# Gathering four items' 16 leftover keys into one tile before they are transposed

## The edit

The 16 leftover keys of the four items of a group are written by POOL (normalised as it writes) into four strips of one tile `few`, and transposed once. ACT copies the four strips of the result to the diagonal blocks of a zeroed 128x512 tile `few_t`, which multiplies a tile of values laid out in the same strips (`v_p`, spread by DVE). The other keys take one transpose of 128 keys an item, or two. The uses of the two PSUM banks change with it: four items of the first query tile or of four streams fill one use (was two items, or two uses for the group), a pair of items of the second tile fills one (was one item), and the gathered tile is a use of its own right behind the group.

```diff
 def turn_uses(a):
 
     at, k = [], 0
-    for n, (kind, _, what) in enumerate(ITEMS[a]):
-        if kind == "meta" or (kind == "prompt" and what[0]):
-            at.append((k, 0, True))
-            k += 1
-        else:
-            h = (n - (LAST[a][GROUP_OF[a][n]] - 3)) % 2
-            at.append((k, h, h == 1))
-            k += h
+    for its in GROUPS[a]:
+        kind, _, what = its[0]
+        for s in range(len(its)):
+            if kind == "meta":
+                at.append((k, 0, True, None))
+                k += 1
+            elif kind == "prompt" and what[0]:
+                at.append((k, 256 * (s % 2), s % 2 == 1, k + 1 if s == 3 else None))
+                k += (0, 1, 0, 2)[s]
+            else:
+                at.append((k, 128 * s, s == 3, k + 1 if s == 3 else None))
+                k += (0, 0, 0, 2)[s]
     return at, k
 
 
 USE, N_USE = zip(*[turn_uses(a) for a in range(2)])
 UB = [0, N_USE[0]]
+
+
+def slot_of(a, n):
+    g = GROUP_OF[a][n]
+    return n - (LAST[a][g] - len(GROUPS[a][g]) + 1)
+
+
+SLOT_COL = (0, 256, 128, 384)
...
+        few = [sb(f"few{n}", [128, 128]) for n in range(2)]
...
+            def zeros_of_turned(a):
+
+                pool.wait_ge(wsum_done, NB * (a + 1))
+                pool.memset(few_t[0][:], 0.0)
+                pool.memset(few_t[1][:], 0.0).then_inc(zeroed, 1)
+
+            def few_keys(a):
+
+                for n, (kind, gp, _) in enumerate(ITEMS[a]):
+                    g, s = GROUP_OF[a][n], slot_of(a, n)
+                    if kind == "meta":
+                        continue
+                    pool.wait_ge(rinv_ready, IB[a] + n + 1)
+                    if fours(a, g) >= 2:
+                        pool.wait_ge(tr_done, uses_upto(a, fourth(a, fours(a, g) - 2)))
+                    c, b8 = (0 if kind == "prompt" else PAST), n % 8
+                    pool.tensor_scalar(few[fours(a, g) % 2][:, 32 * s:32 * s + 16], lg[n % NL][:, c:c + 16], rinv[:, b8:b8 + 1], None,
+                                       ALU.mult).then_inc(few_ready, 1)
...
+                    pe.wait_ge(v_spread, 2 * (a + 1))
+                    for n in range(5):
                         for ch in range(2):
                             col = 256 * (n % 2) + 128 * ch
-                            mm = pe.transpose(bank[5 + n // 2][:, col:col + 128], v_f[:, ch, c:c + 128], ident)
+                            if n < 2:
+                                src = v_f[:, ch, META + 128 * n:META + 128 * n + 128]
+                            else:
+                                src = v_p[:, ch, 4 * (n - 2):4 * (n - 2) + 4, :].rearrange("p b k -> p (b k)")
+                            mm = pe.transpose(bank[5 + n // 2][:, col:col + 128], src, ident)
...
                 def turn(n):
-                    k, h, ends = USE[a][n]
-                    if h == 0:
+                    k, col, ends, small = USE[a][n]
+                    g, s = GROUP_OF[a][n], slot_of(a, n)
+                    if col == 0:
                         if k >= 2:
                             pe.wait_ge(pt_copied, UB[a] + k - 1)
                         else:
                             pe.wait_ge(scores_copied, a + 1)
                             pe.wait_ge(vt_ready, a + 1)
                     pe.wait_ge(pn_ready, IB[a] + n + 1)
-                    for i, (c, _) in enumerate(turned(ITEMS[a][n])):
-                        col = 256 * h + 128 * i
-                        mm = pe.transpose(bank[4 + k % 2][:, col:col + 128], lg[n % NL][:, c:c + 128], ident)
+                    for i, c in enumerate(turned(ITEMS[a][n])):
+                        mm = pe.transpose(bank[4 + k % 2][:, col + 128 * i:col + 128 * i + 128], lg[n % NL][:, c:c + 128], ident)
                     if ends:
                         mm.then_inc(tr_done, 1)
+                    if small is not None:
+
+                        if small >= 2:
+                            pe.wait_ge(pt_copied, UB[a] + small - 1)
+                        else:
+                            pe.wait_ge(vt_ready, a + 1)
+                        pe.wait_ge(few_ready, FB[a] + 4 * fours(a, g) + 4)
+                        pe.transpose(bank[4 + small % 2][:, 0:128], few[fours(a, g) % 2][:], ident).then_inc(tr_done, 1)
 
                 def values(g):
                     kind, gp, what = GROUPS[a][g][0]
@@ -913,23 +981,25 @@
                         pe.wait_ge(o_ready, OB[a] + og - 1)
                     ps = bank[6 + og % 2]
                     if kind == "prompt":
-                        tiles = turned(GROUPS[a][g][0])
+                        tiles = [0, 1, 2] if what[0] else [0, 2]
                         col = 128 * what[2]
-                        for i, (_, vt) in enumerate(tiles):
+                        for i in tiles:
 
                             for gi in range(2):
                                 v = 64 * (2 * gp + gi)
-                                mm = pe.matmul(ps[64 * gi:64 * gi + 64, col:col + 256], v_tok[:, vt, v:v + 64],
-                                               p[:, i, 256 * gi:256 * gi + 256], start=(i == 0), stop=(i == len(tiles) - 1))
+                                src = p[:, i, 256 * gi:256 * gi + 256] if i < 2 else few_t[g % 2][:, 256 * gi:256 * gi + 256]
+                                mm = pe.matmul(ps[64 * gi:64 * gi + 64, col:col + 256], v_tok[:, i, v:v + 64], src,
+                                               start=(i == 0), stop=(i == 2))
                     elif kind == "sample":
                         pe.wait_ge(in_bias, 96 * (a + 1))
                         for n, (_, _, b) in enumerate(GROUPS[a][g]):
-                            cols = slice(128 * n, 128 * n + 128)
+                            cols = slice(SLOT_COL[n], SLOT_COL[n] + 128)
                             v = slice(128 * gp, 128 * gp + 128)
-                            pe.matmul(ps[:, cols], v_c[:, b, v], p[:, 0, cols], start=True, stop=False)
-                            mm = pe.matmul(ps[:, cols], v_tok[:, 4, v], p[:, 1, cols], start=False, stop=True)
+                            if n == 0:
+                                pe.matmul(ps[:], v_tok[:, 3 + b // 4, v], few_t[g % 2][:], start=True, stop=False)
+                            mm = pe.matmul(ps[:, cols], v_c[:, b, v], p[:, 0, cols], start=False, stop=(n == 3))
...
                 def copies(n):
 
-                    k, h, _ = USE[a][n]
+                    k, col, _, small = USE[a][n]
                     kind, gp, what = ITEMS[a][n]
                     g = GROUP_OF[a][n]
-                    slot = n - (LAST[a][g] - len(GROUPS[a][g]) + 1)
                     p, ps = pt[gp][g % 2], bank[4 + k % 2]
                     act.wait_ge(tr_done, UB[a] + k + 1)
                     if g >= 2:
                         act.wait_ge(pv_done, GB[a] + g - 1)
-                    if gp:
-                        act.wait_ge(unit_used, u0 + 17)
+                    act.wait_ge(zeroed, ZEROED * (a + 1))
                     if kind == "prompt":
                         t, gi, r = what
-                        view = p[:].rearrange("p i (g r q) -> p g i r q", g=2, r=2)
+                        view = p[:].rearrange("p i (g r q) -> p g r i q", g=2, r=2)
                         if t:
-                            nc.scalar.activation(view[:, gi, :, r % 2, :], ps[:, 0:384].rearrange("p (i q) -> p i q", i=3),
+                            nc.scalar.activation(view[:, :, r % 2, 0:2, :], ps[:].rearrange("p (g i q) -> p g i q", g=2, i=2),
                                                  ACT.Copy).then_inc(pt_copied, 1)
                         else:
-                            nc.scalar.activation(view[:, :, 0:2, r % 2, :], ps[:].rearrange("p (g i q) -> p g i q", g=2, i=2),
+                            nc.scalar.activation(view[:, :, :, 0, :], ps[:].rearrange("p (r g q) -> p g r q", g=2, r=2),
                                                  ACT.Copy).then_inc(pt_copied, 1)
                     elif kind == "sample":
-                        c = 128 * (slot - 1)
-                        two = ps[:].rearrange("p (b i q) -> p i b q", b=2, i=2)
-                        nc.scalar.activation(p[:, 0, c:c + 256].rearrange("p (b q) -> p b q", b=2), two[:, 0], ACT.Copy)
-                        for s in range(2):
-                            b = what - 1 + s
-                            ins = nc.scalar.activation(p[:, 1, c + 128 * s:c + 128 * s + 128], two[:, 1, s], ACT.Copy,
-                                                       scale=cst[:, C_BSEL + b:C_BSEL + b + 1])
-                        ins.then_inc(pt_copied, 1)
+                        nc.scalar.activation(p[:, 0, :].rearrange("p (b1 b2 q) -> p b2 b1 q", b1=2, b2=2),
+                                             ps[:].rearrange("p (b2 b1 q) -> p b2 b1 q", b1=2, b2=2), ACT.Copy).then_inc(pt_copied, 1)
                     else:
                         nc.scalar.activation(p[0:META, 0, 0:128], ps[0:META, 0:128], ACT.Copy).then_inc(pt_copied, 1)
```

(98 more changed lines are left out.)

## The program it belongs to

```python
# per block of queries; the indexer chose idx, ok masks what is not admitted
logits = jnp.einsum('qgrd,qkgd->qgrk', qg, kg).astype(jnp.float32) * HEAD_DIM ** -0.5
bias = rel_table[rel_bucket(k_pos[idx] - qp[:, None])]
logits = logits + bias.reshape(nq, n_sel, N_KV_HEADS, GROUP).transpose(0, 2, 3, 1).astype(jnp.float32)
logits = jnp.where(ok[:, None, None, :], logits, NEG_INF)
p = jax.nn.softmax(logits, axis=-1).astype(vg.dtype)
return jnp.einsum('qgrk,qkgd->qgrd', p, vg).reshape(nq, N_HEADS * HEAD_DIM)
```

## Baseline

| What the page says | Value |
|---|---|
| profiled execution, its time | 1799.41 us |
| span of the core | 1797.6 us |
| PE busy | 1773.3 us (99%) |
| DVE busy | 1068.2 us (59%) |
| ACT busy | 715.7 us (40%) |
| POOL busy | 223.6 us (12%) |
| PE's share of the chain that ended last | 90% |
| DVE's split of a weight unit, `w_lo` (L1308), mean of one | 1288 ns |

### One profiled run, no edit

How to read it: one execution, slowest core, us unless ns; L and a number is a source line. 1 busy time by engine, 2 the same in 40 slices (tenths; PEclk the granted TensorE clock), 3 DMA queues, 4 the chain that set the end, 5 groups by cost and what they waited for, 6 DMA issues and landing times.

```text
span 1797.6 us, 27817 instructions
## 1 busy us (share of the span) xinstructions
PE 1773.3 (99%) x10014; PEld 1736.3 (97%) x10014; DVE 1068.2 (59%) x1848; ACT 715.7 (40%) x1139; POOL 223.6 (12%) x266
## 2 busy tenths in 40 slices
PE   9999999999999999999999999999999999999997
PEld 8988999999999999999999999999999889999997
DVE  7976855544587755554476655554458756555533
ACT  5366433333368433333222343333323554333331
POOL 5000300001235400001100200000140004000010
PEclk9999999999999999999999999999999999999998
DMA  8311333333333433334433333333454113433341
GB/s 304 121 36 60 111 123 122 123 119 128 122 111 106 132 129 118 124 114 136 139 117 117 119 118 125 121 124 120 136 187 161 48 48 95 133 132 118 129 141 59
DMA packets 63844, 216.96 MB, mean 121 GB/s; under 512 B 7153, under 2 KB 8769, under 8 KB 63521
## 3 DMA queue, kind: packets, MB, share of 16 engines
q1 hardware_dynamic: 59520, 202.25, 34.1%
q0 software_dynamic: 3280, 12.12, 2.2%
q10 hardware_dynamic: 976, 1.70, 0.3%
HBM read 212.38 MB, written 3.66 MB: 120 GB/s over the span
## 4 chain that ended last, share of the span: by engine, by line
PE 90%; DVE 6%; ACT 3%; issue 1%; DMA 0%; DVEq 0%; ACTq 0%
PE bank L705 26%; PE bank L704 26%; PE bank L703 26%; DVE w_lo L1308 2%; PE bank L903 1%; PE bank L859 1%; PE bank L880 1%; PE bank L861 1%; PE bank L860 1%; PE bank L922 1%; ACT w_hi L1026 1%; PE bank L886 1%; DVE work_b L1465 0%; DVE cv L1641 0%; PE bank L929 0%
## 5 line engine op out<-in xcount | busy, mean ns | idle before, releaser
L1308 DVE TENSOR_TENSOR w_lo<-raw,w_hi 128x1024 fp32r<-128x1024 f32 x382 | 490.4, 1288 | 312.3 <-ACT w_hi L1026 310.7
L703 PE MATMUL bank<-a_hi,w_hi 128*128 128x400 f32 (+2 forms) x1936 | 673.3, 348 | 1.1 <-DVE w_lo L1308 1.1
L704 PE MATMUL bank<-a_lo,w_hi 128*128 128x400 f32 (+2 forms) x1936 | 666.0, 344 | 0.0
L705 PE MATMUL bank<-a_hi,w_lo 128*128 128x400 f32 (+2 forms) x1936 | 665.3, 344 | 0.0
L1026 ACT ACTIVATE w_hi<-raw 128x1024 fp32r<-128x1024 f32 x382 | 399.9, 1052 | 345.7 <-PE bank L705 339.2
L703 PEld LDWEIGHTS bank<-a_hi,w_hi 128*128 128x128 f32 (+1 forms) x1936 | 362.5, 187 | 5.2 <-issue 1.2
L705 PEld LDWEIGHTS bank<-a_hi,w_lo 128*128 128x128 f32 (+1 forms) x1936 | 364.8, 188 | 0.6
L704 PEld LDWEIGHTS bank<-a_lo,w_hi 128*128 128x128 f32 (+1 forms) x1936 | 362.7, 187 | 2.6
L705 PE MATMUL bank<-h_hi,w_lo 128*128 128x400 f32 (+1 forms) x704 | 240.8, 342 | 0.0
L704 PE MATMUL bank<-h_lo,w_hi 128*128 128x400 f32 (+1 forms) x704 | 240.1, 341 | 0.0
L703 PE MATMUL bank<-h_hi,w_hi 128*128 128x400 f32 (+1 forms) x704 | 239.2, 340 | 0.0
(11 more groups left out here) (251 smaller groups left out, 1770.3 us busy)
## 6 DMA issues: line engine op xcount, KB each, us to landing
raw<-in_w_all SPq DMA_DIRECT2D x382, 512.0 KB, 3.5
bias_p<-rel_scratch POOLq DMA_DIRECT2D x2, 2176.0 KB, 11.0
k_s<-in_ck_t POOLq DMA_DIRECT2D x4, 512.0 KB, 8.6
v_c<-in_cv POOLq DMA_DIRECT2D x2, 1024.0 KB, 15.9
ki_s<-in_cki_t POOLq DMA_DIRECT2D x4, 256.0 KB, 5.4
x<-in_x_t SPq DMA_DIRECT2D x2, 400.0 KB, 6.4
x<-in_x_t ACTq DMA_DIRECT2D x2, 400.0 KB, 6.9
out_v_t<-v_f POOLq DMA_DIRECT2D x2, 400.0 KB, 5.0
```

Of the source, the lines that this page charges most:

```text
L703: pe.matmul(out, wh, hi[:, kc, c0:T], start=(first and n == 0), stop=False)
L704: pe.matmul(out, wh, lo[:, kc, c0:T], start=False, stop=False)
L705: mm = pe.matmul(out, wl, hi[:, kc, c0:T], start=False, stop=(last and n == len(blocks) - 1))
L1308: nc.vector.tensor_tensor(w_lo[:, s, :], raw[:, s, :], w_hi[:, s, :].bitcast(F32), ALU.subtract).then_inc(lo_ready, 1)
```

## Timing with the edit

The kernel now needs 1.9% more time.

The changed kernel took 1832.55 us (1832.03 to 1833.87 in four runs) against 1799.53 us before (the median of four runs, three at 1798.11 to 1799.64 us and one at 2925.82 us, which no other run comes near): 33 us more, a ratio of 1.0189 (95% interval 1.0171 to 1.0206). The direction was forecast, the size was not: 1815 us with a range up to 1827 us.

A forecast was written before the change was run, and what follows sets the result against it. PE was taken to bound the attention core and the program. Sum: 1799.4 - 7.9 (transposes) + 22 (15 joints) + 2 (second-tile groups) + 0.5 = 1816 us; predicted 1815 us, range 1803 to 1827 us.

The forecast's parts named there:

- the chain: Joints of four-item groups: transpose 0.27, row minimum 0.31, normalising 0.30, row minimum 0.31, exponential 0.42, copy 0.58: 2.2 us, about 2.5 with hand-offs.
- 1.1 us of its own work meanwhile: At a joint, PE has about one step, 1.1 us, of its own work while the chain runs.
- 0.2 us for each of the eight joints: Second query tile, 8 groups: only the bank is tight, 0.2 us lost at each, 2 us in all.
- POOL's work of 0.42 us an item: Attention core: POOL's strips run beside the other work; no term in the sum.
- the saving at 7.9 us: Attention cores: three transposes fewer per group of four, 72 over 24 groups at 0.11 us of issue, 7.9 us saved.
- DVE's spread of the values: DVE's spread adds at most about 1 us in all; the sum carries 0.5 us.
- 24 us for the joints: Waits at the joints: 22 us at 15 four-item joints plus 2 us at 8 groups of the second query tile.
- 1.5 us at each of 15: Joints of groups whose four items fill one bank: late release and bank copy lose 1.5 us each, 22 us in all.
- a weight split now and then: In the joints' chain: now and then a 1.29 us weight split falls between its links.
- The count of 15 joints: Four-item groups filling one bank: 16 such groups, 15 joints taken, 1.5 us lost at each.

## Afterwards

### Why the direction was right and the size wrong

**The main cause.** The change packs the transposes of four items into one PSUM bank and signals once, at the fourth. That one signal also releases the row buffers of all four items, and those of the first two come free two steps later than before. DVE's next row minimum waits for it, the exponential for that, and ACT's copy of the full bank stands behind the exponential in ACT's program, while PE wants that bank one step after filling it. Releasing each row buffer at its own item's transpose, and nothing else, took the kernel from 1832.55 to 1798.50 us, 34 us less. Taking the copy ahead of the exponential as well gave 1787.56 us. So the two waits cost 45.0 us, and the change without them gains 10.4 us against 1797.98 us. They arise at 14 joints, places where such a group of four ends and the next begins: seven groups in each attention core fill one bank with four items and have a later item that reuses their first row buffers.

**Rightly seen.** The prediction named the chain (transpose, row minimum, normalising, row minimum, exponential, copy, next transpose), and the trace shows it in that order. It gave PE 1.1 us of its own work meanwhile: in the kernel without the two waits, where nothing holds it up, PE goes from the fourth transpose to the next group's first in 1.2 us, the mean of the 14 joints. It took 0.2 us for each of the eight joints behind groups of the second query tile; they grew by 0.24 us each. POOL's work of 0.42 us an item was rightly left out: with the gather removed the kernel took 1832.44 us.

It set the saving at 7.9 us, 72 transposes of 0.11 us; the kernel without the two waits was 10.4 us faster. The other 2.5 us were not isolated. Three things may have a part: the granted clock (1.00 from 1398 to 1498 us in that kernel, 0.97 in the kernel before), the value products of the streams, which are 48 instructions fewer at the same columns, and the release by each item's own transpose, which is a step earlier than before for two items of such a group. DVE's spread of the values, priced at 0.5 us, can't be seen beside that.

**The step that failed: 24 us for the joints, of which 1.5 us at each of 15.** The two waits took 45.0 us. The chain was sized too short, and a lower clock behind the joints stood at nothing.

First, the chain itself. The sum took six instructions, 2.2 us, and 2.5 us with hand-offs, and set the other work of DVE down as a weight split now and then. Where nothing else stands in it, the chain has about that length: at one joint (121.40 to 123.83) the changed kernel goes from the fourth transpose to the next in 2.4 us. But over the 14 joints the mean is 3.6 us, up to 4.9 us, which is 2.4 us more than the 1.2 us without the waits, and not 1.5: 34 us in all. The programs of DVE and ACT have other work between the links. At the first joint a top-k round stood between the row minima (88.33 and 89.71, where the round itself began at 88.96), and it took 3.2 us. At the second joint a weight split of 1.22 us and a top-k round made it 2.7 us between the two row minima (96.38 to 99.09), and 4.9 us in all. At nine of the 14 joints the two row minima are more than 1 us apart, and at a joint where they are 0.83 us apart (157.64) ACT has a weight split of 1.04 us between exponential and copy, and it took 3.9 us.

Second, the clock, which the sum left out. Behind six of the joints, the two with the longest waits among them, the granted clock averaged 0.58 to 0.76 in the six to eight us from the next group's first transposes to its fourth item's, between the levels of 1.2 and 2.4 GHz, while PE worked without a pause. These six stretches took 9.5 us longer than the same ones in the kernel without the waits, at 1.00 there; the other 16 stretches differ by 0.4 us in all. By the Trainium skill ("TensorE: Matmul & The Clock Gate", "What's actually happening") the array has a full and a half-rate state, and idling brings the lower one. The trace agrees, with 0.64 after the second joint's waits of 0.77 and 3.02 us, though not after every joint: behind the first, with waits of 0.63 and 1.66 us, the clock stayed at 1.00. Where the clock falls varies a little: in the kernel without the gather it averaged 0.91 from 102 to 112 us, and 0.77 in the changed kernel, with the same waits and a total time within 0.2 us.

So the 45.0 us are, up to 0.6 us: 34.2 us from the fourth transpose to the next at the 14 joints, 1.9 us at the eight behind groups of the second tile, and 9.5 us of work at the lower clock behind them. The count of 15 joints for 14 hardly matters.

**The two waits cost more together than apart.** With neither the kernel took 1787.56 us, with the late release alone 1807.46 us (19.9 us more), with the late copy alone 1798.50 us (10.9 us more), with both 1832.55 us (45.0 us more). The copy hangs on the very exponential that the release delays. And most of the low clock came with both: over the whole program the granted clock was 0.989 to 0.990 in the runs of the changed kernel, and 0.996 to 0.998 in those with either wait or both taken away. Added to the kernel before, where a bank is wanted two or three steps after it was filled, the late release cost 18.2 us, about the 19.9 us. So neither the copy that comes late for a tight bank nor the late release makes the loss alone.

### What to carry to other kernels

When several writes are packed into one buffer with one signal at the end, look at everything that waits for that signal: here it also released the sources, two of the four of them two steps late. Give the sources a release of their own. And see that no copy stands behind an instruction in its engine's program that itself waits for the consumer. When pricing such a joint, list all that the waiting engines' programs have between the links: the bare chain took 2.4 us here, the mean was 3.6 us. And allow for PE's lower clock behind a wait of some us, which came to a fifth of the loss here.

### What the runs showed of the hardware beside this

POOL's strip of 128x16 took 0.42 us in the median of 96, and up to 1.54 us. Nine of them took 1.47 to 1.54 us, and each of these nine ran beside a weight split of DVE of 1.22 us, whose two inputs `raw` and `w_hi` lie in SBUF. The tile's row of the changed kernel (ns minimum/median/maximum, first and last start):

```profile
L591 POOL TENSOR_SCALAR few<-lg,rinv x96: 409/421/1541, 82.8 to 1508.7; 128x16 f32<-128x16 f32 x96
```

The timeline of the same kernel has the first of the nine, with the two DVE instructions that ran beside it:

```profile
96.94 0.35 DVE L1653 TENSOR_SCALAR lg<-lg,rinv 128x256 f32<-128x256 f32 x1
97.00 1.54 POOL L591 TENSOR_SCALAR few<-lg,rinv 128x16 f32<-128x16 f32 x1 [3.71 <-DVE rinv L1650]
...
97.21 1.22 DVE L1376 TENSOR_TENSOR w_lo<-raw,w_hi 128x1024 fp32r<-128x1024 f32 x1
```

The strip ends at 98.54, just after the split at 98.43. By the Trainium skill ("SBUF — State Buffer", "SBUF: two separate sides") a DVE instruction with both inputs in SBUF and a GpSimd instruction that reads SBUF exclude one another; these nine rows agree, and it was POOL that waited, though the strips' records begin 0.14 to 0.22 us before those of the splits. The 12 strips that ran beside a DVE split with one input in PSUM (`b_lo<-bank,b_hi`, 0.45 to 0.99 us) took 0.42 to 0.49 us, which agrees too. The split itself took 1.22 us here, and 1.22 us with the gather left out. Since the gathered transpose comes two steps later, it cost the program nothing that the runs could show.
